# Summing the modulation row on TensorE instead of with GpSimd's all-reduce

**Profiler page.** How to read it: one execution, slowest core, us unless ns; L and a number is a source line. 1 busy time by engine, 2 the same in 40 slices (tenths; PEclk the granted TensorE clock), 3 DMA queues, 4 the chain that set the end, 5 groups by cost and what they waited for, 6 DMA issues and landing times. The chain is left out here.

```text
span 3810.9 us, 61817 instructions
## 1 busy us (share of the span) xinstructions
PE 3414.8 (90%) x19848; PEld 2989.6 (78%) x19848; DVE 2627.5 (69%) x5191; ACT 1770.1 (46%) x3266; POOL 192.1 (5%) x97
## 2 busy tenths in 40 slices
PE   4889889999999997789799899999968799898798
PEld 3767777789888887677687798898857789687697
DVE  5675569877787777575569787778756466545565
ACT  2344415855555543344328655555534254344353
POOL 0010000001110110010000000111000200000000
PEclk8989999999999998899899999999989899999899
DMA  6623532277777766315332477777743054453253
GB/s 225 231 57 129 171 105 90 62 231 242 243 247 251 245 211 203 104 47 187 138 111 67 123 255 244 241 242 248 251 155 116 22 201 154 155 188 106 90 182 116
DMA packets 271506, 637.17 MB, mean 167 GB/s; under 512 B 38911, under 2 KB 90647, under 8 KB 265198
## 3 DMA queue, kind: packets, MB, share of 16 engines
q1 hardware_dynamic: 233122, 561.56, 45.2%
q10 hardware_dynamic: 38220, 73.55, 5.7%
HBM read 633.89 MB, written 1.15 MB: 167 GB/s over the span
## 5 line engine op out<-in xcount | busy, mean ns | idle before, releaser
L147 PE MATMUL experts_ps_h<-uP_hi,experts_u_hi 128*128 128x256 f32 x1728 | 491.2, 284 | 8.0 <-DVE experts_u_lo L142 7.6
L149 PE MATMUL experts_ps_h<-uP_hi,experts_u_lo 128*128 128x256 f32 x1728 | 489.0, 283 | 0.0
L148 PE MATMUL experts_ps_h<-uP_lo,experts_u_hi 128*128 128x256 f32 x1728 | 488.9, 283 | 0.0
L142 DVE TENSOR_TENSOR experts_u_lo<-kept,experts_u_hi 128x512 fp32r<-128x512 f32 x432 | 351.5, 831 | 161.4 <-ACT experts_u_hi L139 149.8
L139 ACT ACTIVATE experts_u_hi<-kept 128x512 fp32r<-128x512 f32 x432 | 268.5, 630 | 354.5 <-PE experts_ps_h L149 238.5
L142 DVE TENSOR_TENSOR experts_v_lo<-u_w,experts_v_hi 128x512 fp32r<-128x512 f32 x432 | 298.0, 690 | 81.1 <-ACT experts_v_hi L139 73.2
L147 PEld LDWEIGHTS experts_ps_h<-uP_hi,experts_u_hi 128*128 128x128 f32 x1728 | 330.7, 191 | 28.1 <-DVE experts_u_lo L142 20.9
L147 PE MATMUL expert_y<-experts_v_hi,experts_w_hi 128*128 128x512 f32 x864 | 339.1, 393 | 1.1 <-DVE experts_w_lo L142 1.1
L148 PE MATMUL expert_y<-experts_v_lo,experts_w_hi 128*128 128x512 f32 x864 | 338.7, 392 | 0.0
L148 PEld LDWEIGHTS experts_ps_h<-uP_lo,experts_u_hi 128*128 128x128 f32 x1728 | 330.8, 191 | 7.3
L149 PE MATMUL expert_y<-experts_v_hi,experts_w_lo 128*128 128x512 f32 x864 | 336.1, 389 | 0.0
(11 more groups left out here) (551 smaller groups left out, 8158.0 us busy)
## 6 DMA issues: line engine op xcount, KB each, us to landing
u_w<-in_peer_v SPq DMA_DIRECT2D x256, 512.0 KB, 4.4
kept<-in_peer_u SPq DMA_DIRECT2D x216, 512.0 KB, 4.5
kept<-in_ada_w_all ACTq DMA_DIRECT2D x140, 512.0 KB, 5.4
up_w<-in_ffn_w_up SPq DMA_DIRECT2D x44, 1024.0 KB, 5.8
od_in_w<-in_od_w_in SPq DMA_DIRECT2D x36, 1024.0 KB, 5.1
in_w<-in_w_in SPq DMA_DIRECT2D x48, 752.0 KB, 5.7
turns<-in_w_gate SPq DMA_DIRECT2D x32, 1024.0 KB, 5.3
down_w<-in_ffn_w_down SPq DMA_DIRECT2D x44, 512.0 KB, 3.7
```

The costliest lines, as they stand in the source:

```text
L142: return dve.tensor_tensor(self.lo[at], value, self.hi[at].bitcast(F32), ALU.subtract)
L147: pe.matmul(out, left.hi[left_at], right.hi[right_at], start=start, stop=False, skip_group_check=skip)
L148: pe.matmul(out, left.hi[left_at], right.lo[right_at], start=False, stop=False, skip_group_check=skip)
L149: return pe.matmul(out, left.lo[left_at], right.hi[right_at], start=False, stop=stop, skip_group_check=skip)
```

**Starting point.**

| | before |
|---|---|
| time, median of 2 runs | 3812.69 us (3812.68 to 3812.71) |
| the profiled execution's own time | 3812.68 us |
| its span | 3810.9 us |
| TensorE busy | 3414.8 us, 90% |
| VectorE busy | 2627.5 us, 69% |
| ScalarE busy | 1770.1 us, 46% |
| GpSimd busy | 192.1 us, 5% |
| GpSimd's all-reduce (L367) | 35 times, 121.0 us |
| mean granted TensorE clock | 0.953 of full speed |

**Task.**

```python
cs = jax.nn.silu(c)
for i in range(DEPTH):
    mod = (cs @ ada_w[i] + ada_b[i])[:, None, :]
    sh_m, sc_m, g_m, sh_f, sc_f, g_f = jnp.split(mod, 6, axis=-1)
```

**Modification.** The sum over the partitions becomes a TensorE product of a column of ones with `acc`, in float32, written to one partition of a PSUM bank of its own. TensorE does it in step 4, between the hidden values of the next tile and the adding up of the present one. ScalarE copies the row from PSUM to a memory of its own, a part of `slotT` that is not in use during `experts`, and stores it from there. The wait for the store moves from the next unit's first load to the next unit's copy. GpSimd has no work left in the stage.

```diff
@@ class SpreadModulation
-        self.total = self.w[:, 0, 0]
+        self.ones = s.sb("mod_ones", [P, 1])
+        self.row = row
+        self.ps = s.ps("mod_ps", [P, self.CW])
...
     def begin_vector(self, dve):
+        dve.memset(self.ones[:], 1.0)
         dve.memset(self.bias[:], 0.0).then_inc(self.ready, 1)
         dve.sem_inc(self.added, 1)
-
-    def begin_pool(self, pool):
-        pool.sem_inc(self.summed, 1)
+        dve.sem_inc(self.summed, 1)

     def begin_act(self, act):
+        act.sem_inc(self.row_done, 1)
         act.sem_inc(self.stored, 16)

     def load(self, sync, unit, m, col, q):
...
             sync.wait_ge(self.added, unit * KD + 1)
-            sync.wait_ge(self.stored, unit * 16 + 16)
             sync.dma_start(self.bias[0:1], self.ada_b[m].unsqueeze(0)[:, at]).then_inc(self.bias_in, 16)
...
-    def sum(self, pool, unit):
-        pool.wait_ge(self.added, unit * KD + (KD + 1))
-        pool.sem_inc(self.begun, 1)
-        pool.partition_all_reduce(self.total, self.acc[:], P, REDUCE.add).then_inc(self.summed, 1)
+    def sum(self, pe, unit):
+        pe.wait_ge(self.added, unit * KD + (KD + 1))
+        pe.wait_ge(self.row_done, unit + 1)
+        pe.matmul(self.ps[0:1, :], self.ones[:], self.acc[:], start=True, stop=True).then_inc(self.summed, 1)

     def keep(self, act, unit, m, col):
         act.wait_ge(self.summed, unit + 2)
-        act.dma_start(self.mods[m].unsqueeze(0)[:, bass.ds(col, self.CW)], self.total[0:1]).then_inc(self.stored, 16)
+        act.wait_ge(self.stored, unit * 16 + 16)
+        act.activation(self.row, self.ps[0:1, :], ACT.Copy).then_inc(self.row_done, 1)
+        act.wait_ge(self.row_done, unit + 2)
+        act.dma_start(self.mods[m].unsqueeze(0)[:, bass.ds(col, self.CW)], self.row).then_inc(self.stored, 16)
@@ def experts, TensorE
                 def step(h, u, loads, unit, m, col):
                     if not is_last(h):
                         hidden(h + 1, u + 1)
+                    if m is not None and u == 4:
+                        work.sum(pe, unit)
                     add_up(h + EARLY, u, stop=is_last(h))
                 rounds(pe, step)
-
-            @block.gpsimd
-            def _(pool):
-                def step(h, u, loads, unit, m, col):
-                    if m is not None and u == 4:
-                        work.sum(pool, unit)
-                work.begin_pool(pool)
-                rounds(pool, step)
```

More of the change, by code:

```diff
@@ L13 @@
 AX = mybir.AxisListType
-REDUCE = bass.bass_isa.ReduceOp
 P = 128
@@ L317, with __init__ @@
     CW = 512
-    def __init__(self, s, room, silu, ada_w, ada_b, mods):
+    def __init__(self, s, room, silu, ada_w, ada_b, mods, row):
         self.silu, self.ada_w, self.ada_b, self.mods = silu, ada_w, ada_b, mods
@@ L323, in __init__ @@
         self.acc = room.tile(self.CW)
-        self.total = self.w[:, 0, 0]
+        self.ones = s.sb("mod_ones", [P, 1])
+        self.row = row
+        self.ps = s.ps("mod_ps", [P, self.CW])
         self.w_in = [s.sem("mod_w_in0"), s.sem("mod_w_in1")]
         self.ready, self.added, self.summed = s.sem("mod_ready"), s.sem("mod_added"), s.sem("mod_summed")
-        self.bias_in, self.stored = s.sem("mod_bias_in"), s.sem("mod_stored")
-        self.begun = s.sem("mod_begun")
+        self.bias_in, self.row_done, self.stored = s.sem("mod_bias_in"), s.sem("mod_row_done"), s.sem("mod_stored")
     def begin_vector(self, dve):
+        dve.memset(self.ones[:], 1.0)
         dve.memset(self.bias[:], 0.0).then_inc(self.ready, 1)
         dve.sem_inc(self.added, 1)
-    def begin_pool(self, pool):
-        pool.sem_inc(self.summed, 1)
+        dve.sem_inc(self.summed, 1)
     def begin_act(self, act):
+        act.sem_inc(self.row_done, 1)
         act.sem_inc(self.stored, 16)
@@ L1669, in _, with experts @@
                     ins.then_inc(hot_done, 1)
-def experts(nc, name, uP, table, kept, sources, pre_v, y, silu, ada, mods, spread):
+def experts(nc, name, uP, table, kept, sources, pre_v, y, slotT, silu, ada, mods, spread):
     RING = 2
@@ L1703, in experts @@
         ps_h = s.ps("ps_h", [P, 2, 512])
-        work = SpreadModulation(s, Room(kept[:, IN_RING:].rearrange("p n t -> p (n t)")), silu, *ada, mods)
+        work = SpreadModulation(s, Room(kept[:, IN_RING:].rearrange("p n t -> p (n t)")), silu, *ada, mods, slotT[0:1, 0:2].rearrange("p a t -> p (a t)"))
         u_hi, u_split, u_used = s.sem("u_hi"), s.sem("u_split"), s.sem("u_used")
@@ L3009, in expert_layer @@
             y = stack.enter_context(nc.psum_tensor(f"expert_y{l}", [P, TB, D], F32))
-            experts(nc, f"experts{l}", uP, table, kept, up_weights, vs, y, g.silu, (a["ada_w_all"], a["ada_b_all"]), a["mods"], spread)
+            experts(nc, f"experts{l}", uP, table, kept, up_weights, vs, y, slotT, g.silu, (a["ada_w_all"], a["ada_b_all"]), a["mods"], spread)
         residual_norm(nc, f"ffn_out{l}", x, y, a["mods"][l][FFN_GATE:FFN_GATE + D], a["ln2_g"][l], a["ln2_b"][l])
```

**After the run.** Change in run time: +0.61%.

The kernel takes 3837.4 us after the change (median of 2 runs, 3837.2 to 3837.6), against 3812.7 us before: 24.7 us more. Over all seven runs of the kernel after the ratio is 1.0061 with a 95% interval of 1.0042 to 1.0081, which is 23.3 us (16.0 to 30.9). The granted clock is 0.953 in both profiled executions.

The account below looks back on a forecast made before the run. The prediction took TensorE to bound the expert stages: 3812.7 us plus 30 for the products minus 6 of returned idle time is 3836.7; with possible type-change gaps it said 3838 us, range 3824 to 3852.

Parts of the forecast that it names:

- two terms: In the expert stages: idle time returned, counted as 6 us; possible gaps around the product, 3 to 10 us in all.
- TensorE is the limit, at full clock: In both expert stages TensorE sets the pace, busy 543.10 of 546.66 us and 509.64 of 513.44 us, clock 1.00.
- GpSimd's reduction runs beside it: In the expert stages, the 35 removed GpSimd reductions of about 3.5 us lie beside TensorE's work.
- The stretched splits of VectorE: Beside a GpSimd reduction, VectorE's two splits of u stretch to 3.33 us; removing this and ScalarE's wait returns at most 8.3 us.
- the idle time given back: TensorE's idle time in the expert stages, 0.24 us per unit: at most 8.3 us over 35 units, counted as 6 us.
- The one gap of 0.50 us: On TensorE, the only gap seen despite VectorE's stretched splits and ScalarE's late start: 0.50 us.
- ScalarE's wait for the stored row: In the expert stages, this wait makes ScalarE start the next split 3.62 us late.
- the product costs 0.86 us: On TensorE, one plain fp32 ones product per unit takes two records of 0.43 us; 35 cost 30 us.
- the change of type: Either side of the product on TensorE, a possible gap of 0.1 to 0.3 us each time, 3 to 10 us in all.
- the copy on ScalarE moves nothing: The row copy adds about 0.6 us to ScalarE, busy 53% of the time, and leaves the total unchanged.

**Why the time came out as predicted, and which two terms were wrong.**

The main cause of the outcome: TensorE sets the pace of the expert rounds, and the change puts one fp32 product into each of 35 rounds, which costs more there than the wait that the same change takes away. In us for one unit of six tiles, each worked out from the starts of one instruction over 16 or 17 units of the first layer (in the second the kernel before took 34.23 us, +0.51, and the others the same to 0.03 us):

| kernel | one unit | against the floor |
|---|---|---|
| before | 34.17 | +0.45 |
| wait for the store taken away, sum on GpSimd | 33.71 | 0 |
| after, with the product left out | 33.72 | 0 |
| after | 34.88 | +1.16 |
| after, with the product twice | 35.72 | +2.00 |
| after, with an fp32r product in place of the fp32 one | 33.93 | +0.21 |

35 * 1.16 = 40.6 us added and 35 * 0.45 = 15.8 us given back leave 24.8 us (23.8 us with the second layer's 0.51 us for its 17 units); 24.7 us were measured. The rest of the program differed by 2 to 3 us in each of three parts, so the agreement to 0.1 us is luck, and the agreement to a few us is not.

- That TensorE is the limit, at full clock, and that GpSimd's reduction runs beside it: right. In the kernel after TensorE was busy for all of 558.0 us of the first layer's rounds, at a granted clock of 1.00. With the reduction left on GpSimd and only the wait for the store taken away, the kernel took 3795.9 us (3790.2 to 3802.0), and TensorE showed no idle time. GpSimd's 121 us were never on the path. The stretched splits of VectorE, 3.33 us for two, were unchanged in that run and cost nothing. The Trainium skill, page "GPSIMD Engine Reference", section "Key points", says that GpSimd shares its SBUF interfaces with VectorE and contends with instructions that read two SBUF inputs; the trace agrees: the stretched split is such an instruction, and one took up to 2.73 us in the trace before, where 0.69 us is its median. Not everything beside a reduction is stretched: the gate product behind the splits has two SBUF inputs as well and began within the recorded reduction, and 34 of 35 took their ordinary 0.41 us.
- That the idle time given back is at most 8.3 us, and likely 6 us: wrong, it is about 15.8 us. The step that failed took the profile's idle time for an upper bound on the loss. A product is recorded as busy for 0.28 or 0.39 us but follows the last one after 0.12 or 0.23 us, so the first 0.16 us of a gap are not seen, and the product behind a gap comes 0.10 us late as well. A gap shown as 0.30 us had cost 0.56 us, and over 16 units 3.6 us of idle time stood for 7.2 us lost. The one gap of 0.50 us that the prediction read was that of the weight loads, at 1046.40 us of the trace before; the product there shows 0.08 us of idle time and was 0.24 us late, with the next one 0.10 us late. The cause named for it, ScalarE's wait for the stored row, was right; the other one named with it, VectorE's stretched splits, had no part.
- That the product costs 0.86 us, 30 us in all, and the change of type perhaps 3 to 10 us, of which the forecast took up 1.3 us with no row behind it: right in the 0.86 us, wrong in the share for the edges. With the product done twice, the second one added 0.84 us to a unit, so about 0.86 us is the product and 0.3 us its edges, paid once. They are about 10 us over 35 units, the top of the stated range. With an fp32r product in the same place they were gone.
- That the copy on ScalarE moves nothing: right. With the product left out and the copy kept, a unit took 33.72 us, as without the copy.

So the total, 3838 us forecast and 3837.4 us measured, is that close by luck: two terms were each about 9 to 10 us too small, with opposite signs. The slower outcome itself did not hang on that: even the full 15.8 us is less than the 30 us of the bare product.

Of the engine for such a sum the Trainium skill, page "GPSIMD Engine Reference", section "Engine selection", advises GpSimd for a reduction along the partitions. In this kernel the measurement agrees: 3795.9 us with GpSimd and a buffer of its own, against 3837.4 us with TensorE. Section "When to use GPSIMD" also calls GpSimd the only option for it; here the two differ, since TensorE does the same sum with a column of ones in 1.16 us of its time, where GpSimd needs about 3.5 us.

**What to carry to other kernels.**

Where one engine is full, take nothing to it, however short, from an engine that is nearly idle: 121 us on GpSimd were free, and 35 products on TensorE cost 40.6 us. A change can hold two parts with opposite signs; here the gain belonged to the buffer of its own and the moved wait, which needed no change of engine and give 0.9956 alone. On a pipelined engine read the distance between starts against the ordinary distance, not the idle time, and time a single product of another type by how much later its neighbours begin.

**What was not expected of the hardware.**

An fp32 product of 128x1 with 128x512 between fp32r products holds the stream back by 1.14 us at full clock, 0.28 us more than its two records of 0.43 us: 0.09 us ahead of it, 0.09 us after it and 0.10 us on the second product behind it. Two in a row pay that once. In the kernel after, the weight load of the product behind it starts only with that product, as the timeline of PEld shows:

```profile
871.26 0.09 PEld L366 LDWEIGHTS experts_mod_ps<-kept,experts_mod_ones 128*1 128x1 f32 x2
872.21 0.19 PEld L146 LDWEIGHTS expert_y<-experts_v_hi,experts_w_hi 128*128 128x128 f32 x1 [0.86 <-issue]
872.32 0.19 PEld L147 LDWEIGHTS expert_y<-experts_v_lo,experts_w_hi 128*128 128x128 f32 x1
```

Ordinary loads are recorded one product ahead: the load at 872.32 belongs to the product that starts at 872.54. So it is also with the fp32r product in the same place, where the load at 866.64 belongs to the product that starts at 866.87, and there were no edges:

```profile
866.52 0.09 PEld L367 LDWEIGHTS experts_mod_ps<-uP_hi,experts_mod_ones 128*1 128x1 f32 x1
866.64 0.19 PEld L146 LDWEIGHTS expert_y<-experts_v_hi,experts_w_hi 128*128 128x128 f32 x1
```

And behind a gap of the kernel before, where the load at 1080.69 us starts together with its product, the second product is 0.10 us late as well. The edges may be this load, no longer hidden; that is argued from the traces and no run here separates it.
